# Sharing the chunk recurrence of a state-space mixer between VectorE and GpSimd

## The chip, the cores and the metric

The kernel runs on one core of one Trainium2 chip. A core has the engines TensorE (PE in the profile, its weight loads PEld), VectorE (DVE), ScalarE (ACT), GpSimd (POOL) and SyncE (SP), each with its own queue of instructions; SP issues most DMAs. The metric is the device time of one execution in microseconds. Before the change three runs took 3919.42, 3928.28 and 3929.0 us (median 3928.28).

## The reference, cut to what matters

One layer of an encoder over two sequences (2048 and 1024 tokens, width 1024): input projection, two mixers side by side (an SSD scan, and a diagonal complex state-space model, "S5"), output projection and layer norm, then a mixture of experts. All in 32 bits. The part that matters here is the S5 scan over time:

```python
lam_bar = jnp.exp(lam * step)                       # complex, per group and state
bu = jnp.einsum('blgi,gpi->blgp', ugc, b_bar)
_, states = lax.associative_scan(_diag_recurrence,
    (jnp.broadcast_to(lam_bar, bu.shape), bu), axis=1, reverse=reverse)
y = y + jnp.real(jnp.einsum('blgp,gip->blgi', states, c_out))   # for both directions
```

There are 32 groups of 64 complex states, run in two directions. Also needed is `mod = silu(c) @ w_ada + b_ada`, six vectors of 1024 per sequence, of which the last four are used only after the mixers.

## The kernel before, in words

The kernel is a row of stages. Each stage is a block in which every engine has a program of its own; the engines meet at the end of a block (the barrier's records have line L77), and the next stage starts from there. Inside a block the order is written out by hand, with counting semaphores.

The S5 mixer works in chunks of 16 tokens (128 chunks of the long sequence, 64 of the short one). Three stages follow each other:

- `s5_states_in` computes each chunk's own contribution on TensorE; VectorE copies the sums from PSUM to `C.states` (L1140, L1141). `C.states` is [128 partitions, 128 chunks, 2 (real, imaginary), 2 sequences, 32 columns]: a partition is a state of one of two groups, a column is a pair of groups in one direction.
- `s5_carry` (L1216 to L1236) carries the state from chunk to chunk: state[k] += carry * state[k-1], complex. Each of the 127 steps is four VectorE instructions on all 32 columns: two products into `t1`, `t2` (L1229, L1230) and two additions into `C.states` (L1233, L1234). Steps 1 to 63 treat both sequences (128 numbers per partition in an instruction), steps 64 to 127 only the long one (64 numbers). The loops are unrolled: 9 turns of 7 steps, then 8 turns of 8 steps. Each addition waits for what comes before it; the wait before the first addition is followed by a `nop`, the waits after the two additions are not.
- `s5_outputs` turns the carried states into outputs. Its GpSimd program copies states (`enter`, L1313, L1315), VectorE builds `out_e` (L1339 to L1344), TensorE multiplies.

`s5_carry` is no stage of its own. It is handed to `adapt` (L134) as `beside` and is all that VectorE does in that block. `adapt(..., range(2, 6), ...)` computes four of the six modulation vectors meanwhile: SP loads 16 MB of `w_ada` in eight pieces, TensorE multiplies (L197), ScalarE copies the sums out of PSUM (L187), and GpSimd has one instruction, which adds the bias (L179, 2 partitions x 4096):

```python
pool.wait_ge(b_in, 32)
pool.wait_ge(kept, BANKS)
pool.tensor_tensor(rows[:], rows[:], bias[:], ALU.add).then_inc(added, 1)
```

After it SP stores `mod` (L172) and waits for that store. `Steps` (L86) counts instructions on one semaphore: `done` increments, `wait` waits for what was counted, `then` does both.

Of the kernel before, what the change touches and what calls it, by code (L numbers as in the profile page):

```python
# [14 lines left out]
F32 = mybir.dt.float32  # L15
I32 = mybir.dt.int32
ALU = mybir.AluOpType
# [3 lines left out]
P = 128  # L21
# [23 lines left out]
PAIRS = G5 // 2  # L45
# [85 lines left out]
    S.clear()  # L131


def adapt(nc, C, S, c_all, w_ada, b_ada, mod, kinds, ahead=None, beside=None, beside_loads=None):  # L134

    lo, hi = kinds.start * D, kinds.stop * D
    N = hi - lo
    BANKS = N // WIDE  # L140
    KS = 2 * 2 * D // N
    PIECES = KT // KS
    BUFS = 4
    w = w_ada.rearrange("(p k) n -> p k n", p=P)
    with ExitStack() as ctx:
        sb = lambda n, s: ctx.enter_context(nc.sbuf_tensor(f"ada{lo}_{n}", s, F32))
        ct, cs = sb("ct", [P, 2, KT]), sb("cs", [P, KT, 2])
        wt = sb("wt", [P, BUFS, KS, N])
        rows, bias = sb("rows", [2, N]), sb("bias", [2, N])
        c_in, b_in, act_c, mm, kept, added, out = (S(n) for n in ("c_in", "b_in", "act_c", "mm", "kept", "added", "out"))  # L150
        w_in = [S(f"w_in{j}") for j in range(BUFS)]
        with nc.Block() as block:
            @block.sync
            def _(sp):
                def load(n):
                    sp.dma_start(wt[:, n % BUFS], w[:, n * KS:(n + 1) * KS, lo:hi]).then_inc(w_in[n % BUFS], 16)

                sp.dma_start(ct[:], c_all.rearrange("s (p k) -> p s k", p=P)).then_inc(c_in, 16)
                load(0)
                if beside_loads:  # L160
                    beside_loads(sp)
                for n in range(1, BUFS):
                    load(n)
                for s in range(2):
                    sp.dma_start(bias[s:s + 1, :], b_ada[:, lo:hi]).then_inc(b_in, 16)
                for n in range(BUFS, PIECES):
                    sp.wait_ge(mm, n - BUFS + 1)
                    load(n)
                if ahead:
                    ahead(sp)  # L170
                sp.wait_ge(added, 1)
                sp.dma_start(mod[:, lo:hi], rows[:]).then_inc(out, 16)  # L172
                sp.wait_ge(out, 16)

            @block.gpsimd
            def _(pool):
                pool.wait_ge(b_in, 32)
                pool.wait_ge(kept, BANKS)
                pool.tensor_tensor(rows[:], rows[:], bias[:], ALU.add).then_inc(added, 1)  # L179

            @block.scalar
            def _(act):
                act.wait_ge(c_in, 16)
                act.activation(cs[:], ct[:].rearrange("p s k -> p k s"), ACT.Silu).then_inc(act_c, 1)
                act.wait_ge(mm, PIECES)
                for b in range(BANKS):
                    act.activation(rows[:, b * WIDE:(b + 1) * WIDE], C.bank[b][0:2, :], ACT.Copy).then_inc(kept, 1)  # L187

            @block.tensor
            def _(pe):  # L190
                pe.wait_ge(act_c, 1)
                for n in range(PIECES):
                    pe.wait_ge(w_in[n % BUFS], n // BUFS * 16 + 16)
                    for i in range(KS):
                        k = n * KS + i
                        for b in range(BANKS):
                            mul = pe.matmul(C.bank[b][0:2, :], cs[:, k, :], wt[:, n % BUFS, i, b * WIDE:(b + 1) * WIDE], start=k == 0, stop=k == KT - 1)  # L197
                    mul.then_inc(mm, 1)

            @block.vector  # L200
            def _(dve):
                if beside:
                    beside(dve)
    S.clear()
# [1008 lines left out]
    S.clear()  # L1213


def s5_carry(dve, C, done, t1, t2):  # L1216

    before = 0
    for lo, hi, seqs, unroll in ((1, C_P, 2, 7), (C_P, C_S, 1, 8)):
        by = lambda t: t[:].unsqueeze(2).to_broadcast([P, 2, seqs, 2 * PAIRS])  # L1220
        turns = (hi - lo) // unroll
        assert turns * unroll == hi - lo
        with dve.Fori(0, turns) as t:
            steps = Steps(dve, done, t, 4 * unroll, before)
            for n in range(unroll):
                k = t * unroll + lo + n
                at = lambda n: C.states[:, bass.ds(n, 1), :, 0:seqs, :].rearrange("p k r s n -> p (k r) s n")
                last, here = at(k - 1), at(k)
                steps.done(dve.tensor_tensor(t1[:, :, 0:seqs, :], by(C.carry_re), last, ALU.mult))  # L1229
                steps.done(dve.tensor_tensor(t2[:, ::-1, 0:seqs, :], by(C.carry_im)[:, ::-1], last, ALU.mult))  # L1230
                steps.wait(back=1)
                dve.nop(nofuse=True)
                steps.then(dve.tensor_tensor(here, here, t1[:, :, 0:seqs, :], ALU.add))  # L1233
                steps.then(dve.tensor_tensor(here, here, t2[:, :, 0:seqs, :], ALU.add))  # L1234
            steps.end_turn()
        before += 4 * (hi - lo)  # L1236

# [1053 lines left out]
def encoder(nc, A, out_sample, out_prompt):  # L2291
    def scratch(name, shape, dt=F32):
        return nc.dram_tensor(name, shape, dt, kind="Internal").ap()

    with ExitStack() as ctx:
        C = Kept()
        S = Semaphores(nc, ctx)
# [5 lines left out]
        mod = scratch("mod", [2, 6 * D])  # L2303
# [5 lines left out]
        with ExitStack() as front:  # L2309
            own = lambda n, s: front.enter_context(nc.sbuf_tensor(n, s, F32))  # L2310
            C.power_y = [own(f"power_y{c}", [P, PAIRS, 2, T5 + 1]) for c in range(2)]
            C.power_w = [own(f"power_w{c}", [P, PAIRS, 2, T5]) for c in range(2)]
            C.carry_re, C.carry_im = own("carry_re", [P, 2, 2 * PAIRS]), own("carry_im", [P, 2, 2 * PAIRS])
            C.b_bar = own("b_bar", [P, PAIRS, 2, 2, CH5])
            C.d5_diag = own("d5_diag", [CH5, G5, CH5])
            of_dt = ExitStack()
            C.dt_raw = of_dt.enter_context(nc.sbuf_tensor("dt_raw", [P, NT, 2 * HEADS], F32))
            with ExitStack() as of_w_in:
                C.w_in = of_w_in.enter_context(nc.sbuf_tensor("w_in", [P, KT, IN_COLS], F32))

                def load_w_in(sp):
                    sp.dma_start(C.w_in[:], A["w_in"][0].rearrange("(p k) n -> p k n", p=P)).then_inc(C.w_in_here, 16)

                with ExitStack() as of_tables:
                    load_tables, make_tables = s5_tables(nc, C, S, of_tables, A["s5_lam_re"], A["s5_lam_im"], A["s5_log_step"],
                                                         A["s5_b_re"], A["s5_b_im"], A["s5_d"])
                    adapt(nc, C, S, A["c"], A["w_ada"][0], A["b_ada"], mod, range(0, 2), ahead=load_w_in,
                          beside=make_tables, beside_loads=load_tables)
                project(nc, C, S, A["x"], mod, A["conv_w"], A["conv_b"], zs, u, xb, bc)
            C.dt, C.adt, C.dt_to_end, C.from_start, C.whole = (  # L2330
                of_dt.enter_context(nc.sbuf_tensor(n, [P, NT, 2 * HEADS], F32)) for n in ("dt", "adt", "dt_to_end", "from_start", "whole"))
            decays(nc, C, S, A["ssd_dt_bias"], A["ssd_a_log"])
            with ExitStack() as of_ssd:
                C.h_back = of_ssd.enter_context(nc.sbuf_tensor("h_back", [P, NT + 2, SSD], F32))
                scan_back(nc, C, S, xb)
                scan_forward(nc, C, S, xb, bc, zs, A["ssd_d"], y_ssd)
            of_dt.close()
            C.states = own("states", [P, C_S, 2, 2, 2 * PAIRS])
            turned = scratch("turned", [PAIRS, P, 2 * HALF * C_ALL])
            kernels = scratch("kernels", [3, 2, CH5, (2 * T5 - 1) * CH5])  # L2340
            s5_states_in(nc, C, S, u, turned)
            with ExitStack() as of_carry:
                t1, t2 = (of_carry.enter_context(nc.sbuf_tensor(n, [P, 2, 2, 2 * PAIRS], F32)) for n in ("car_t1", "car_t2"))
                carried = S("carried")
                adapt(nc, C, S, A["c"], A["w_ada"][0], A["b_ada"], mod, range(2, 6), beside=lambda dve: s5_carry(dve, C, carried, t1, t2))
            s5_outputs(nc, C, S, turned, kernels, A["s5_c_re"], A["s5_c_im"], yg)
        C.logits, C.gate = kept("logits", [P, NT, NE]), kept("gate", [P, NT, 2])
        C.blocks_end, C.rank = kept("blocks_end", [P, NE], I32), kept("rank", [P, NBLK], I32)
# [55 lines left out]
```

## Time and profile before

| | us |
|---|---|
| runs, median (lowest to highest) | 3928.28 (3919.42 to 3929.0) |
| profiled execution | 3925.81 |
| its span | 3924.1 |
| TensorE busy in the span | 3296.6 (84%) |
| VectorE | 1486.4 (38%) |
| GpSimd | 766.4 (20%) |
| ScalarE | 584.3 (15%) |
| mean granted TensorE clock | 0.921 |

The span is the profiled execution from its first to its last instruction. Shares are means over stages that have different limits; what this change is worth must be read inside its own stage. Durations of instructions come from that one execution.

### The profile page before, as it was taken

The page shows a single profiled execution, that of the slowest core. Times are in us where ns is not written, and L with a number is a line of the kernel's source. Part 1 is how long each engine was busy: PE and PEld are TensorE (multiplying, and loading weights), DVE is VectorE, ACT ScalarE, POOL GpSimd, SP SyncE. Part 2 cuts the span into 40 slices and gives each one's busy share as a digit, 9 for nine tenths or more (in the row PEclk, how much of TensorE's full clock was granted, in tenths as well). Part 3 has the DMA queues.
Part 4 walks back from the last instruction along what each step waited for, and adds up shares of the span by engine and source line. Part 5 has one row for each costly group of instructions (what it writes and reads, how often), then busy time and mean ns, then how long its engine had stood idle before and what let it go on. Part 6 is the DMA issues. An engine that isn't in the chain of part 4 may idle for free. (4 is left out here: it accounts for less than half of the span.)

```text
span 3924.1 us, 36573 instructions
## 1 busy us (share of the span) xinstructions
PE 3296.6 (84%) x10724; PEld 1677.8 (43%) x10725; DVE 1486.4 (38%) x2556; ACT 584.3 (15%) x1079; POOL 766.4 (20%) x722
## 2 busy tenths in 40 slices
PE   5999999946776780967999966999999999999960
PEld 2444444424554530543554533444444444444430
DVE  4033322535886788632333344111111111111126
ACT  0011111202222210101221110111111111111112
POOL 1000000025664101421222220111111111111117
PEclk8999999967987895988999977999999999999985
DMA  5111011132223240345222214344445435442235
GB/s 219 43 46 62 32 70 48 46 108 79 82 83 104 71 188 10 98 125 204 97 86 101 82 43 166 107 141 148 115 119 161 118 108 159 119 128 43 53 85 209
DMA packets 125150, 402.77 MB, mean 103 GB/s; under 512 B 13240, under 2 KB 43704, under 8 KB 116424
## 3 DMA queue, kind: packets, MB, share of 16 engines
q1 hardware_dynamic: 96560, 297.93, 21.6%
q0 software_dynamic: 18144, 66.07, 7.6%
q10 hardware_dynamic: 10368, 37.75, 2.4%
q8 instruction: 46, 0.75, 0.1%
q14 instruction: 32, 0.26, 0.0%
HBM read 282.68 MB, written 119.03 MB: 102 GB/s over the span
## 5 line engine op out<-in xcount | busy, mean ns | idle before, releaser
L2056 PE MATMUL bank<-wg,exp_ht 128*128 x1008 | 455.0, 594 | 1.2 <-DVE exp_ht L2146 1.2
L2056 PE MATMUL bank<-wu,exp_ht 128*128 x1008 | 453.1, 592 | 0.0
L2074 PE MATMUL bank<-wd,exp_hid_t 128*128 x1008 | 442.9, 592 | 0.9 <-ACT exp_hid_t L2115 0.9
L1606 PE MATMUL bank<-mix_wo,mix_yt 128*128 128x512 f32 x768 | 342.0, 599 | 19.5 <-issue 12.0
L432 PE MATMUL bank<-pro_ht,w_in 128*128 128x512 f32 x768 | 336.6, 593 | 0.0
L432 PE MATMUL bank<-w_in,pro_ht 128*128 128x512 f32 x768 | 336.5, 592 | 0.0
L2003 POOL DMA_INDIRECT v<-exp_out,exp_sink x63 | 101.1, 1604 | 1159.0 <-DVE exp_out L2165 1101.7
L2074 PEld LDWEIGHTS bank<-wd,exp_hid_t 128*128 128x128 f32 x1008 | 191.5, 190 | 241.6 <-issue 241.6
L2157 DVE SCALAR_TENSOR_TENSOR exp_scale<-exp_g,row_gate,exp_scale 128x1024 f32<-128x1024 f32 x63 | 80.9, 1285 | 527.8 <-ACT exp_scale L2121 527.8
L2056 PEld LDWEIGHTS bank<-wg,exp_ht 128*128 128x128 f32 x1008 | 188.0, 192 | 213.6 <-issue 213.6
L2056 PEld LDWEIGHTS bank<-wu,exp_ht 128*128 128x128 f32 x1008 | 187.0, 190 | 211.4 <-issue 211.4
L1606 PEld LDWEIGHTS bank<-mix_wo,mix_yt 128*128 128x128 f32 x768 | 143.4, 191 | 188.2 <-issue 176.6
L432 PEld LDWEIGHTS bank<-pro_ht,w_in 128*128 128x128 f32 x768 | 143.0, 190 | 170.5 <-issue 170.5
L432 PEld LDWEIGHTS bank<-w_in,pro_ht 128*128 128x128 f32 x768 | 142.7, 190 | 163.6 <-issue 163.6
L587 POOL TENSOR_TENSOR bac_xw<-bac_rows,dt_to_end 128x512 f32<-128x512 f32 x24 | 28.0, 1170 | 808.3 <-DMA bac_rows<-xb 808.3
L336 DVE SCALAR_TENSOR_TENSOR pro_acc<-pro_raw,pro_cw,pro_acc 128x512 f32<-128x512 f32 x192 | 141.8, 751 | 5.7
L2164 DVE TENSOR_TENSOR exp_out<-bank,exp_scale 128x512 f32<-128x512 f32 x63 | 43.6, 692 | 252.6 <-PE bank L2074 252.6
L2106 ACT ACTIVATE exp_ht<-bank 128x512 f32<-128x512 f32 x63 | 37.7, 598 | 632.1 <-PE bank L2029 632.1
L305 DVE TENSOR_SCALAR pro_ht<-bank,pro_scale,pro_shift 128x512 f32<-128x512 f32 x48 | 38.7, 810 | 211.5 <-PE bank L384 211.4
L2146 DVE COPY exp_ht<-bank 128x512 f32<-128x512 f32 x63 | 43.6, 692 | 196.8 <-PE bank L2033 196.8
L1382 PE MATMUL bank<-out_e,out_bs 64*16 64x256 f32 x256 | 33.8, 408 | 97.9 <-DVE out_e L1344 95.2
L2152 DVE TENSOR_TENSOR exp_hid<-exp_silu,bank 128x512 f32<-128x512 f32 x63 | 43.4, 689 | 175.7 <-PE bank L2056 175.7
(390 smaller groups left out, 4181.6 us busy)
## 6 DMA issues: line engine op xcount, KB each, us to landing
wg<-in_w_gate SPq DMA_DIRECT2D x16, 2048.0 KB, 7.8
wu<-in_w_up SPq DMA_DIRECT2D x16, 2048.0 KB, 9.5
wd<-in_w_down SPq DMA_DIRECT2D x16, 2048.0 KB, 8.7
ada_wt<-in_w_ada SPq DMA_DIRECT2D x12, 2048.0 KB, 11.7
pro_xt<-in_x SPq DMA_DIRECT2D x6, 2048.0 KB
mix_xt<-in_x SPq DMA_DIRECT2D x6, 2048.0 KB, 12.8
v<-mix_kept_v ACTq DMA_DIRECT2D x24, 512.0 KB, 2.6
h<-mix_h ACTq DMA_DIRECT2D x24, 512.0 KB, 2.6
```

The source lines that it names most:

```text
L305: dve.tensor_scalar(ht[:, m % 2, k, :], turned[k % 2][:, :], scale[:, s, k:k + 1], shift[:, s, k:k + 1], ALU.mult, ALU.add).then_inc(h_rea ...
L336: tap = dve.scalar_tensor_tensor(out=acc[:, n % 2, :], in0=x_k, scalar=cw[:, c, k:k + 1], in1=acc[:, n % 2, :], op0=ALU.mult, op1=ALU.add)
L432: mul = pe.matmul(ring[o % RING][:, :], left, right, start=k == 0, stop=k == KT - 1)
L1606: mul = pe.matmul(C.bank[2 + 2 * (a % 2) + q][:, :], yt[:, j, k, a * P:(a + 1) * P], wo[:, k, q * WIDE:(q + 1) * WIDE], start=k == 0, stop ...
L2003: pool.indirect_dma_start(out=v_dram, out_offset=bass.IndirectOffsetOnAxis(ap=sink[:, j:j + 1], axis=0), in_=out[:, j, :], in_offset=None, ...
L2056: mul = pe.matmul(bank[:, :], ht[:, j, k, :], flat(of[:, bass.ds(e % 2, 1), k * DE:(k + 1) * DE]), start=k == 0, stop=k == KT - 1)
L2074: mul = pe.matmul(bank[:, :], hid_t[:, j, k, :], flat(wd[:, bass.ds(e % 2, 1), k * D + q * WIDE:k * D + (q + 1) * WIDE]), start=k == 0, st ...
L2106: act.activation(ht[:, j, 0:4, :].rearrange("p k n -> p (k n)"), x0[:, :], ACT.Copy).then_inc(taken0, 1)
L2146: dve.tensor_copy(ht[:, j, 4:KT, :].rearrange("p k n -> p (k n)"), x1[:, :]).then_inc(taken1, 1)
L2152: dve.tensor_tensor(hid[:], silu[:], up_b[:, :], ALU.mult).then_inc(hid_done, 1)
L2157: dve.scalar_tensor_tensor(out=scale[:], in0=g2[:, 1, :], scalar=C.row_gate[:, 1, one(b)], in1=scale[:], op0=ALU.mult, op1=ALU.add).then_i ...
L2164: dve.tensor_tensor(out[:, j, 0:WIDE], out0[:, :], scale[:, 0:WIDE], ALU.mult).then_inc(out0_read, 1)
```

## The change

The 32 columns are divided. VectorE keeps columns 0 to 19, GpSimd takes columns 20 to 31 in a loop of the same form, with scratch tiles and a semaphore of its own; no column depends on another. GpSimd runs its loop in `adapt` ahead of the bias addition, by a new argument `beside_pool`. In both loops every wait is now followed by a `nop`, three in a step where there was one. Steps, turns and order are the same. Per instruction VectorE now has 80 numbers per partition (then 40) and GpSimd 48 (then 24).

```diff
@@ adapt
             @block.gpsimd
             def _(pool):
+                if beside_pool:
+                    beside_pool(pool)
                 pool.wait_ge(b_in, 32)
                 pool.wait_ge(kept, BANKS)
                 pool.tensor_tensor(rows[:], rows[:], bias[:], ALU.add).then_inc(added, 1)
@@ s5_carry
-def s5_carry(dve, C, done, t1, t2):
+def s5_carry(eng, C, done, t1, t2, cols):
...
-        by = lambda t: t[:].unsqueeze(2).to_broadcast([P, 2, seqs, 2 * PAIRS])
+        by = lambda t: t[:, :, cols].unsqueeze(2).to_broadcast([P, 2, seqs, cols.stop - cols.start])
...
+            def settle(back=0):
+                steps.wait(back=back)
+                eng.nop(nofuse=True)
+
...
-                steps.done(dve.tensor_tensor(t1[:, :, 0:seqs, :], by(C.carry_re), last, ALU.mult))
-                steps.done(dve.tensor_tensor(t2[:, ::-1, 0:seqs, :], by(C.carry_im)[:, ::-1], last, ALU.mult))
-                steps.wait(back=1)
-                dve.nop(nofuse=True)
-                steps.then(dve.tensor_tensor(here, here, t1[:, :, 0:seqs, :], ALU.add))
-                steps.then(dve.tensor_tensor(here, here, t2[:, :, 0:seqs, :], ALU.add))
+                steps.done(eng.tensor_tensor(t1[:, :, 0:seqs, :], by(C.carry_re), last, ALU.mult))
+                steps.done(eng.tensor_tensor(t2[:, ::-1, 0:seqs, :], by(C.carry_im)[:, ::-1], last, ALU.mult))
+                settle(1)
+                steps.done(eng.tensor_tensor(here, here, t1[:, :, 0:seqs, :], ALU.add))
+                settle()
+                steps.done(eng.tensor_tensor(here, here, t2[:, :, 0:seqs, :], ALU.add))
+                settle()
@@ encoder
-                t1, t2 = (of_carry.enter_context(nc.sbuf_tensor(n, [P, 2, 2, 2 * PAIRS], F32)) for n in ("car_t1", "car_t2"))
-                carried = S("carried")
-                adapt(..., range(2, 6), beside=lambda dve: s5_carry(dve, C, carried, t1, t2))
+                first, rest = slice(0, 20), slice(20, 2 * PAIRS)
+                (t1, t2), (p1, p2) = ([of_carry.enter_context(nc.sbuf_tensor(f"car_{n}{i}", [P, 2, 2, cols.stop - cols.start], F32)) for i in range(2)]
+                                      for n, cols in (("t", first), ("p", rest)))
+                carried, pool_carried = S("carried"), S("pool_carried")
+                adapt(..., range(2, 6),
+                      beside=lambda dve: s5_carry(dve, C, carried, t1, t2, first),
+                      beside_pool=lambda pool: s5_carry(pool, C, pool_carried, p1, p2, rest))
```

## Rows read from the trace of the kernel before

**Rows 1.** Busy time by stretch around the stage (columns named in its first line).
```profile
core 0: us, PE busy (x) PEld busy (x) DVE busy (x) ACT busy (x) POOL busy (x), PEclk, DMA share, GB/s
1405.00:1475.00 70.00, 56.61 (x128) 10.95 (x128) 61.87 (x228) 5.42 (x10) 0.72 (x1) 0.92 0.59 241
1475.00:1556.00 81.00, 0.00 (x0) 0.00 (x0) 66.67 (x281) 0.00 (x0) 8.07 (x1) 0.50 0.00 1
```
**Rows 2.** Waits, 1400 to 1570 us: waiter, releaser: total us, times, longest.
```profile
PE bank L1382 <- DVE out_e L1344: 95.2, 1, 95.2
```
**Rows 3.** Timeline, both sequences: start us, duration us, instruction, idle before it.
```profile
1405.69 0.29 DVE L1229 TENSOR_TENSOR car_t<-carry_re,states 128x128 f32<-128x128 f32 x1 [1.63 <-PEq L77]
...
1406.86 0.29 DVE L1229 TENSOR_TENSOR car_t<-carry_re,states 128x128 f32<-128x128 f32 x1
1407.07 0.28 DVE L1230 TENSOR_TENSOR car_t<-carry_im,states 128x128 f32<-128x128 f32 x1
1407.37 0.29 DVE L1233 TENSOR_TENSOR states<-states,car_t 128x128 f32 x1
...
1408.02 0.29 DVE L1229 TENSOR_TENSOR car_t<-carry_re,states 128x128 f32<-128x128 f32 x1
```
**Rows 4.** Timeline, long sequence alone: one step, then the turn of the loop.
```profile
1546.29 0.22 DVE L1229 TENSOR_TENSOR car_t<-carry_re,states 128x64 f32<-128x64 f32 x1
1546.43 0.22 DVE L1230 TENSOR_TENSOR car_t<-carry_im,states 128x64 f32<-128x64 f32 x1
1546.72 0.23 DVE L1233 TENSOR_TENSOR states<-states,car_t 128x64 f32 x1
1546.98 0.23 DVE L1234 TENSOR_TENSOR states<-states,car_t 128x64 f32 x1
1547.76 0.23 DVE L1229 TENSOR_TENSOR car_t<-carry_re,states 128x64 f32<-128x64 f32 x1 [0.55 <-DVE states L1234]
```
**Rows 5.** Timeline: the bias addition on GpSimd in the middle of VectorE's loop.
```profile
1474.28 8.79 POOL L179 TENSOR_TENSOR ada_rows<-ada_rows,ada_bias 2x4096 f32<-2x4096 f32 x1 [91.61 <-ACTq L152]
1474.34 8.88 DVE L1234 TENSOR_TENSOR states<-states,car_t 128x128 f32 x1
1483.10 0.25 SPq L172 DMA_DIRECT2D mod<-ada_rows  x1
```
**Rows 6.** Timeline: the stage's end and the next one's start.
```profile
1555.12 0.23 DVE L1234 TENSOR_TENSOR states<-states,car_t 128x64 f32 x1
1556.80 0.33 SPq L1275 DMA_DIRECT2D out_c<-in_s_c_re  x1
1558.14 0.41 POOL L1302 COPY out_bs<-b_bar 128x64 f32<-128x64 f32 x2
1560.24 0.74 POOL L1302 COPY out_bs<-b_bar 128x64 f32<-128x64 f32 x1
```
**Rows 7.** Groups by shape, GpSimd's first bias addition: busy us, mean ns, idle before.
```profile
L179 POOL TENSOR_TENSOR ada_rows<-ada_rows,ada_bias 2x2048 f32<-2x2048 f32 x1 | 4.5, 4527 | 41.5 <-ACTq L152 41.5
```
**Rows 8.** Timeline, forward scan: GpSimd beside VectorE and alone, ScalarE ahead of it.
```profile
1002.82 1.90 POOL L701 TENSOR_TENSOR fwd_sums_f<-le,adt 128x1024 f32<-128x1024 f32 x1
1002.97 2.03 DVE L893 TENSOR_SCALAR fwd_y<-fwd_y,fwd_root 128x512 f32<-128x512 f32 x1 [1.94 <-POOL fwd_root L723]
1011.03 1.04 POOL L710 TENSOR_TENSOR fwd_skip<-fwd_rows,fwd_d 128x512 f32<-128x512 f32 x1
1012.03 1.89 POOL L715 TENSOR_TENSOR fwd_weight_b<-ge,dt 128x1024 f32<-128x1024 f32 x1
1015.74 0.19 ACT L811 ACTIVATION_READ_ACCUMULATOR fwd_square<-fwd_y 128x1 f32 x1
1016.08 0.19 POOL L721 TENSOR_SCALAR fwd_root<-fwd_total 128x1 f32<-128x1 f32 x1 [2.16 <-ACT fwd_square L811]
1016.36 0.55 POOL L723 TENSOR_TENSOR fwd_root<-fwd_root,minus_half 128x1 f32<-128x1 f32 x1
```
**Rows 9.** DMAs by line, 1380 to 1570 us: KB each, median us to landing.
```profile
ada_ct<-in_c SPq DMA_DIRECT2D x1, 8.0 KB, 1.8
```

More of the change, by code:

```diff
@@ L131, in constants, with adapt @@
     S.clear()
-def adapt(nc, C, S, c_all, w_ada, b_ada, mod, kinds, ahead=None, beside=None, beside_loads=None):
+def adapt(nc, C, S, c_all, w_ada, b_ada, mod, kinds, ahead=None, beside=None, beside_loads=None, beside_pool=None):
     lo, hi = kinds.start * D, kinds.stop * D
@@ L1213, in s5_states_in @@
     S.clear()
-def s5_carry(dve, C, done, t1, t2):
+def s5_carry(eng, C, done, t1, t2, cols):
     before = 0
     for lo, hi, seqs, unroll in ((1, C_P, 2, 7), (C_P, C_S, 1, 8)):
-        by = lambda t: t[:].unsqueeze(2).to_broadcast([P, 2, seqs, 2 * PAIRS])
+        by = lambda t: t[:, :, cols].unsqueeze(2).to_broadcast([P, 2, seqs, cols.stop - cols.start])
         turns = (hi - lo) // unroll
         assert turns * unroll == hi - lo
-        with dve.Fori(0, turns) as t:
-            steps = Steps(dve, done, t, 4 * unroll, before)
+        with eng.Fori(0, turns) as t:
+            steps = Steps(eng, done, t, 4 * unroll, before)
+            def settle(back=0):
+                steps.wait(back=back)
+                eng.nop(nofuse=True)
             for n in range(unroll):
                 k = t * unroll + lo + n
-                at = lambda n: C.states[:, bass.ds(n, 1), :, 0:seqs, :].rearrange("p k r s n -> p (k r) s n")
+                at = lambda n: C.states[:, bass.ds(n, 1), :, 0:seqs, cols].rearrange("p k r s n -> p (k r) s n")
                 last, here = at(k - 1), at(k)
-                steps.done(dve.tensor_tensor(t1[:, :, 0:seqs, :], by(C.carry_re), last, ALU.mult))
-                steps.done(dve.tensor_tensor(t2[:, ::-1, 0:seqs, :], by(C.carry_im)[:, ::-1], last, ALU.mult))
-                steps.wait(back=1)
-                dve.nop(nofuse=True)
-                steps.then(dve.tensor_tensor(here, here, t1[:, :, 0:seqs, :], ALU.add))
-                steps.then(dve.tensor_tensor(here, here, t2[:, :, 0:seqs, :], ALU.add))
+                steps.done(eng.tensor_tensor(t1[:, :, 0:seqs, :], by(C.carry_re), last, ALU.mult))
[5 more added lines that the diff above has]
+                settle()
             steps.end_turn()
@@ L2342, in encoder @@
             with ExitStack() as of_carry:
-                t1, t2 = (of_carry.enter_context(nc.sbuf_tensor(n, [P, 2, 2, 2 * PAIRS], F32)) for n in ("car_t1", "car_t2"))
-                carried = S("carried")
-                adapt(nc, C, S, A["c"], A["w_ada"][0], A["b_ada"], mod, range(2, 6), beside=lambda dve: s5_carry(dve, C, carried, t1, t2))
+                first, rest = slice(0, 20), slice(20, 2 * PAIRS)
+                (t1, t2), (p1, p2) = ([of_carry.enter_context(nc.sbuf_tensor(f"car_{n}{i}", [P, 2, 2, cols.stop - cols.start], F32)) for i in range(2)]
+                                      for n, cols in (("t", first), ("p", rest)))
+                carried, pool_carried = S("carried"), S("pool_carried")
+                adapt(nc, C, S, A["c"], A["w_ada"][0], A["b_ada"], mod, range(2, 6),
+                      beside=lambda dve: s5_carry(dve, C, carried, t1, t2, first),
+                      beside_pool=lambda pool: s5_carry(pool, C, pool_carried, p1, p2, rest))
             s5_outputs(nc, C, S, turned, kernels, A["s5_c_re"], A["s5_c_im"], yg)
```

## The prediction

> **What bounds the kernel now.** The chain of waits that ended last on the page reaches back only through the last stage, so I went to the stage itself. First view: busy time by stretch. The stage has two halves [rows 1]. To about 1475 us TensorE multiplies `w_ada` and VectorE runs the recurrence; from 1475 to 1556 us TensorE and ScalarE have nothing and no DMA runs, and VectorE's loop is all that is left. Second view: the waits. TensorE's first product of the next stage had waited 95.2 us, for VectorE [rows 2]. Third view: the timeline at the stage's end. The last addition ends at 1555.35, and the next stage's first record stands at 1556.80, 1.45 us later [rows 6]. So the time from 1405.69 to 1555.35, 149.7 us, is on the path, and whichever engine ends this stage sets its length. What must be asked: how long is VectorE's loop, how long is GpSimd's, what stands behind GpSimd's, and do the two loops disturb each other.
>
> How the 149.7 us are made: a step with both sequences is 1.16 us [rows 3] (instructions of 0.29, the second product starts 0.21 after the first, the first addition 0.30 after that, the two additions take 0.65), with the long one alone 0.95 (0.14 + 0.29 + 0.26 + 0.26) [rows 4]. 63 x 1.16 + 64 x 0.95 = 133.9. A turn of the loop costs 0.55 of idleness where 0.03 is usual, so 0.5 more; 17 turns are 8.5. One addition took 8.88 instead of 0.29, 8.6 more [rows 5]. Sum 151.0, within 1.3 of the trace. The additions are short against their fixed part: halving the numbers (128 to 64) takes 0.21 off a step, 3.2 ns a number.
>
> **VectorE's part.** With 80 numbers a step is 0.95 + 16 x 0.0032 = 1.00, with 40 it is 0.87. 63 x 1.00 + 64 x 0.87 + 8.5 = 127.2. Two waits a step now have a `nop` behind them. Its price: the wait with a nop lets the first addition start 0.21 to 0.22 after the first product's end, the wait without one lets the second start 0.03 after the first's [rows 3, 4], so at most 0.18; at least nothing, as issuing may be what spaces the first addition. GpSimd starts 0.15 after ScalarE's end across a wait with a nop, and 0.09 after its own end across one without [rows 8], so 0.06, and I take that: 254 x 0.06 = 15, range 0 to 46. VectorE alone: 142, range 127 to 173. The 8.6 of the bias addition go from its loop, since that now comes behind GpSimd's loop.
>
> **GpSimd's part.** No row shows a small two-input product or sum there. From above: the bias additions took 4.53 us for 2048 numbers [rows 7] and 8.79 for 4096 [rows 5], so 2.08 ns a number and 0.27 fixed: 0.37 for 48 numbers, 0.32 for 24. From below: 1.04 for 512 and 1.89 for 1024 with a broadcast input, 1.66 ns and 0.19 fixed, so 0.27 and 0.23; one number takes 0.19 [rows 8]. I take the middle, 0.32 and 0.27; a copy of 64 numbers with four dimensions, about 0.2 (two in 0.41) [rows 6], says that short rows alone are not dear. Queued instructions start 0.04 before their predecessor's recorded end (1011.03 + 1.04 against 1012.03) [rows 8].
>
> A step on GpSimd: second product 0.28 after the first, first addition 0.28 after that (the first product is long settled: 0.32 + 0.15 < 0.56); then 0.32 + 0.15 to the second addition and 0.32 + 0.15 to the next step. That is 1.50 with both sequences and, with 0.27, 0.23 + 0.23 + 0.42 + 0.42 = 1.30 after. 63 x 1.50 + 64 x 1.30 = 177.7, and 17 turns at VectorE's 0.5 are 8.5: 186.2 alone. Bounds: 0.19 each with 0.09 after a wait gives 0.15 + 0.15 + 0.28 + 0.28 = 0.86 a step, 118 in all; 0.37 and 0.32 with 0.15 + 0.12 after a wait (the dearer nop) give 0.66 + 1.28 = 1.94 and 0.56 + 1.18 = 1.74, 242 in all.
>
> **What they cost each other.** A row of the path shows it: VectorE's addition that started 0.06 after GpSimd's bias addition ended 0.15 after it, 8.88 us for 0.29 [rows 5]. The scan shows the same: VectorE's scaling, begun 0.15 into a 1.90 us product on GpSimd, ends at 1005.00, behind that product's end at 1004.72 [rows 8]. The other way a copy of 64 numbers on GpSimd takes 0.74 beside VectorE's products, about 0.2 without [rows 6]. So the two take turns. VectorE needs its turn for the numbers alone, about 1.0 ns each (0.29 against 0.22 for 64 more), 0.08 then 0.04. Behind GpSimd's two waits a step there is a gap of 0.15 in which VectorE's turn fits for nothing; between the queued ones it pushes GpSimd back. Four turns a step would be 63 x 0.32 + 64 x 0.16 = 30; I take two of the four, 15. Bounds: 0, and at worst a whole VectorE instruction (0.24, then 0.20) before each of GpSimd's, 63 x 0.96 + 64 x 0.80 = 112. GpSimd's loop: 201. VectorE is delayed more (each of its instructions may find GpSimd's 0.32 running), but has 59 us of room to 201.
>
> The Trainium skill (SBUF — State Buffer, "Who interferes with whom") has this as a rule: a VectorE instruction with two inputs in SBUF and a GpSimd instruction that reads SBUF exclude each other for the whole instruction. The trace agrees, with the 8.88 us above. All eight instructions of a step are of that kind; taken to the letter, fixed parts included, the rule leads to the first rival below, and were there no such rule the 15 us would be missing from the sum.
>
> **What stands behind GpSimd's loop.** The bias addition, hidden before in the middle, now starts when the loop ends: 0.1 + 8.79 [rows 5]. Then SP's store of `mod`, 0.25 to issue, and its landing; the nearest is a small load, 1.8 [rows 9]: 2.0 together. 10.9 in all, at least 8.8, and at most 14. Nothing else waits for it: TensorE and ScalarE are through at 1475 and the loads need nothing of GpSimd, whose queue was idle for 91.6 us [rows 5]. The next stage's `enter` copies need all columns either way. TensorE is idle from 1475 on, at a granted 0.50, which is its level of 1.2 GHz [rows 1], and stays so longer; it starts the next stage as cold as before, so I count nothing (a colder start than cold is not to be seen in a row). One semaphore more to clear: under 0.1.
>
> **Sum.** The stage: 201 + 10.9 = 212 instead of 149.7, so +62.6. Own time of the profiled execution 3925.8 (span 3924.1 and 1.7 around it) becomes 3988; the median of the runs is 2.5 above it, which gives 3991.
>
> **The rivals.**
> - *Serial work.* Each engine's instruction waits for the whole of the other's, fixed part too, with dear nops, or short rows of 12 numbers cost GpSimd half as much again. For it: 0.74 for a copy of about 0.2. Against: VectorE's blocked addition needed only 0.15 after the release. GpSimd's loop 186 + 112 = 298, or 1.5 x 186 = 279; stage 290 to 309, so 4069 to 4087.
> - *VectorE becomes the bound through its nops.* If GpSimd's instructions are near 0.2 (loop 118 to 150) and a nop costs 0.18, VectorE needs 173 and with the collisions some 10 to 20 more: 3962 to 3972. For it: the 0.21 after a wait with a nop in both loops. Against: it needs the cheap end on the one engine and the dear end on the other.
> - *Faster.* GpSimd's small instructions at the fixed cost of 0.19 and cheap waits: its loop is 118 + 15 = 133, and VectorE's 127 with free nops ends within that. With 10.9 behind it the stage is 144: 3923, and with no pushing back 129 or VectorE's 127: 3908. It decides at a loop of 149.7 - 10.9 = 138.8, or 1.03 us a step with turns taken off; four instructions and two waits (0.15 each) leave 0.19 for each instruction. For it: 0.19 for a one-number instruction. Against: both fits put 48 numbers at 0.27 or more.
>
> **Chances.** The forecast's mechanism (GpSimd's loop sets the end, taking turns) 0.67, with 3950 to 4045 as its own range; serial work or dear rows 0.18; VectorE by its nops 0.08; faster or none 0.07. A change under 0.3% (12 us) can't be told from none here. The last rival falls half on each side of that: faster 0.04, the same 0.03, to which comes 0.02 for a GpSimd loop between 127 and 151 us with the mechanism of the forecast: the same 0.05. Slower 0.91. Range 3942 to 4085: it leaves out the gains and all but the very serial end.
>
> **What would show it.** GpSimd's small instructions at 0.27 to 0.37 without a collision; its step at 1.4 to 1.8 us, then 1.2 to 1.5; VectorE's loop ending before GpSimd's, some of its instructions at 0.4 to 0.6 instead of 0.24; no 8.88 us addition; the bias addition right behind GpSimd's last step, about 8.8, and the next stage 3.5 us after it. The prediction fails if GpSimd's loop is under 139 us, or if VectorE's ends last.

## The result, and the profile after

The changed kernel takes 3966.27 us (median of 4 runs, 3960.29 to 3969.86) against 3928.23: slower, ratio 1.0100 (95% interval 1.0080 to 1.0121). In a later set of runs it was 3968.16 against 3925.92, ratio 1.0111 (1.0096 to 1.0125). Forecast was 3991: the right sign, the right engine at the stage's end, and a loss 1.65 times too large. The profiled execution took 3963.12 us (before 3925.81), its span is:

```profile
span 3961.4 us, 38286 instructions
PE 3295.2 (83%) x10724; PEld 1677.6 (42%) x10725; DVE 1489.3 (38%) x2556; ACT 584.2 (15%) x1079; POOL 895.6 (23%) x1230
```

GpSimd has 508 instructions more (4 x 127). VectorE has as many as before and is as long busy, with fewer numbers in each: each takes longer than it does without GpSimd's loop (e2 below). By stretch (first half, the rest of GpSimd's loop, what stands behind it), as in [rows 1]:

```profile
core 0: us, PE busy (x) PEld busy (x) DVE busy (x) ACT busy (x) POOL busy (x), PEclk, DMA share, GB/s
1406.00:1476.00 70.00, 56.56 (x128) 10.97 (x128) 55.46 (x211) 5.39 (x10) 52.77 (x187) 0.92 0.59 241
1476.00:1583.00 107.00, 0.00 (x0) 0.00 (x0) 75.62 (x297) 0.00 (x0) 75.24 (x320) 0.50 0.00 0
1583.00:1598.00 15.00, 0.00 (x0) 0.00 (x0) 0.00 (x0) 1.15 (x1) 10.18 (x3) 0.50 0.02 5
```

The stretch without TensorE has grown from 81 to about 122 us, and its last 15 have neither TensorE nor VectorE in them. The waits say who is late: TensorE's first product of the next stage waited 95.2 us before [rows 2], now

```profile
PE bank L1390 <- DVE out_e L1352: 134.6, 1, 134.6
```

39.4 more; the profiled execution is 37.3 longer, so all of the loss is in this stage. What follows the stage took 2364.5 us, before 2367.3: the longer idle time of TensorE, at a granted 0.50 in both, cost nothing afterwards. The timeline at the stage's end, where [rows 6] had VectorE last and 1.45 us to the next stage:

```profile
1572.74 0.28 DVE L1241 TENSOR_TENSOR states<-states,car_t 128x40 f32 x1
...
1583.15 0.23 POOL L1241 TENSOR_TENSOR states<-states,car_p 128x24 f32 x1 [0.15 <-POOL states L1239]
1583.74 8.79 POOL L181 TENSOR_TENSOR ada_rows<-ada_rows,ada_bias 2x4096 f32<-2x4096 f32 x1 [0.35 <-POOL states L1241]
1592.56 0.25 SPq L172 DMA_DIRECT2D mod<-ada_rows  x1
1596.84 0.33 SPq L1283 DMA_DIRECT2D out_c<-in_s_c_re  x1
```

VectorE ends at 1573.02, GpSimd at 1583.38; then the bias addition, nobody beside it, then 4.3 us for the store and the barrier. GpSimd's loop began at 1406.20: 177.2 us. A step of both sequences in the middle of a turn, beside [rows 3]:

```profile
1409.02 0.28 POOL L1236 TENSOR_TENSOR car_p<-carry_re,states 128x48 f32<-128x48 f32 x1 [0.15 <-POOL states L1241]
1409.07 0.33 DVE L1236 TENSOR_TENSOR car_t<-carry_re,states 128x80 f32<-128x80 f32 x1
1409.26 0.28 POOL L1237 TENSOR_TENSOR car_p<-carry_im,states 128x48 f32<-128x48 f32 x1
1409.32 0.32 DVE L1237 TENSOR_TENSOR car_t<-carry_im,states 128x80 f32<-128x80 f32 x1
1409.55 0.29 POOL L1239 TENSOR_TENSOR states<-states,car_p 128x48 f32 x1
1409.61 0.33 DVE L1239 TENSOR_TENSOR states<-states,car_t 128x80 f32 x1
1409.99 0.28 POOL L1241 TENSOR_TENSOR states<-states,car_p 128x48 f32 x1 [0.15 <-POOL states L1239]
1410.04 0.33 DVE L1241 TENSOR_TENSOR states<-states,car_t 128x80 f32 x1
1410.42 0.28 POOL L1236 TENSOR_TENSOR car_p<-carry_re,states 128x48 f32<-128x48 f32 x1 [0.15 <-POOL states L1241]
```

GpSimd's step is 1.40: 0.24 and 0.29 to the queued instructions, then twice an instruction and 0.15. VectorE goes in step with it here, each instruction starting 0.05 behind GpSimd's and taking 0.33 where 0.24 is its own time (e2). It isn't always so: with both sequences VectorE's steps change between 1.14, out of step, and 1.41, in step (median 1.30); with the long one alone nearly all are 1.25 like GpSimd's. Out of step it can be VectorE that is ahead, and then GpSimd's instructions are the stretched ones:

```profile
1418.24 0.24 DVE L1239 TENSOR_TENSOR states<-states,car_t 128x80 f32 x1
1418.32 0.30 POOL L1237 TENSOR_TENSOR car_p<-carry_im,states 128x48 f32<-128x48 f32 x1
1418.58 0.24 DVE L1241 TENSOR_TENSOR states<-states,car_t 128x80 f32 x1
1418.61 0.35 POOL L1239 TENSOR_TENSOR states<-states,car_p 128x48 f32 x1
```

Counted over the whole loop: 42 of VectorE's 508 instructions start while none of GpSimd's runs, and none of them takes more than 0.244; the other 466 take 0.30 (80 numbers, 0.24 alone) and 0.27 (40 numbers, 0.20 alone) on average, 0.38 at most. Of GpSimd's 252 instructions of 48 numbers, 78 start while none of VectorE's runs and take 0.288 at most; the other 174 take 0.30 on average, 0.38 at most. So only an instruction that starts while the other engine's is running is held up, and VectorE's nearly always start so.

### The profile page after: what moved, and what is told of

Read it like the earlier page. It is cut to its first block and busy times, and to the rows that moved or that the text cites. A ratio compares the mean times of both kernels' runs of the same rounds, so it can differ in the third digit from the quotient of the medians.

```text
span 3961.4 us, 38286 instructions
## 1 busy us (share of the span) xinstructions
PE 3295.2 (83%) x10724; PEld 1677.6 (42%) x10725; DVE 1489.3 (38%) x2556; ACT 584.2 (15%) x1079; POOL 895.6 (23%) x1230
```

## The experiments

The theory after the two traces (A): GpSimd's loop is as long as its own instructions and waits; it ends the stage, with the bias addition behind it; VectorE is slowed but early. The rivals: taking turns makes GpSimd's loop long, the nops are to blame, or the tail is the whole loss. "Loop" is from an engine's first to its last record of the recurrence.

| | ratio to before (95%) | GpSimd's loop, us | VectorE's loop, us |
|---|---|---|---|
| before (own profile) | 1 | none | 149.7 |
| changed | 1.0100 (1.0080 to 1.0121) | 177.2 | 166.8 |
| e1, GpSimd alone | one run | 175.7 | none |
| e2, VectorE's 20 columns alone | one run | none | 152.7 |
| e3, changed, bias on TensorE | 1.0075 (1.0058 to 1.0092) | 177.3 | 166.9 |
| e4, before with nops | 1.0053 (1.0036 to 1.0069) | none | 166.9 |
| e5, before, bias on TensorE | 0.9979 (0.9970 to 0.9989) | none | 141.0 |
| e6, division by sequence | 0.9971 (0.9959 to 0.9983) | 101.0 | 136.6 |
| e7, changed, lean VectorE | 1.0099 (1.0081 to 1.0116) | 178.8 | 134.4 |
| e8, 28 and 4 columns | 1.0060 (1.0045 to 1.0076) | 158.1 | 158.2 |
| e9, e6 with fewer turns | 0.9966 (0.9952 to 0.9979) | 101.2 | 132.4 |
| e10, e5 with fewer turns | 0.9961 (0.9950 to 0.9973) | none | 137.4 |
| e11, changed again | 1.0111 (1.0096 to 1.0125) | 177.1 | 166.8 |

**e1, GpSimd's loop alone.**
```diff
-                      beside=lambda dve: s5_carry(dve, C, carried, t1, t2, first),
+                      beside=None,
```


> The changed kernel with VectorE's loop left out (columns 0 to 19 aren't carried from chunk to chunk). Theory A, GpSimd's loop is as long as its own instructions and waits and VectorE pushes it back by next to nothing: its steps stay at 1.41 and 1.25 us, the loop at 174 to 177 us (177.2 with VectorE beside it), the stage and the kernel lose under 4 us, profiled time 3959 to 3966. Rival B, taking turns is what makes it long (the forecast had 15 us of it): the loop falls to about 162 us, kernel about 3950. Rival C, whole instructions wait for each other: under 150 us.

The loop is 175.7 us, 1.5 less than beside VectorE. Its groups by shape (busy us, mean ns, idle before):

```profile
L1237 POOL TENSOR_TENSOR car_p<-carry_im,states 128x48 f32<-128x48 f32 x63 | 18.0, 286 | 0.0
L1237 POOL TENSOR_TENSOR car_p<-carry_im,states 128x24 f32<-128x24 f32 x64 | 15.1, 236 | 0.0
```
Beside VectorE the same groups read:
```profile
L1237 POOL TENSOR_TENSOR car_p<-carry_im,states 128x48 f32<-128x48 f32 x63 | 18.3, 291 | 0.0
L1237 POOL TENSOR_TENSOR car_p<-carry_im,states 128x24 f32<-128x24 f32 x64 | 15.1, 236 | 0.0
```

So collisions cost GpSimd next to nothing in this kernel; rivals B and C are out. The kernel's one time, 3969.99, is no shorter than the changed one's.

**e2, VectorE's 20 columns alone.**
```diff
-                      beside_pool=lambda pool: s5_carry(pool, C, pool_carried, p1, p2, rest))
+                      beside_pool=None)
```


> The changed kernel with GpSimd's loop left out (columns 20 to 31 aren't carried); the bias addition is back in the middle. VectorE's 20 columns with three nops a step, alone. If a nop costs 0.06 us as forecast: loop 142 + 8.6 for the bias addition = 151 us. From the unlocked steps seen beside GpSimd (1.15 and 1.02 to 1.14 us): 63 x 1.15 + 64 x 1.02 + 8.5 + 8.6 = 155 us. If a nop costs 0.18: 182 us. Kernel 3927 to 3932 in the first two. Lockstep with GpSimd is shown if the loop is at least 10 us shorter than the 167 us beside GpSimd.

152.7 us, 8.5 of it again the bias addition in the middle: 144.2 of its own. Beside GpSimd it took 166.8, so 22.6 us are GpSimd's doing. VectorE's additions (second one, by shape), alone and then beside GpSimd:

```profile
L1241 DVE TENSOR_TENSOR states<-states,car_t 128x80 f32 x63 | 15.3, 242 | 6.5
L1241 DVE TENSOR_TENSOR states<-states,car_t 128x40 f32 x64 | 12.8, 200 | 6.9 <-DVE states L1239 0.4
```
```profile
L1241 DVE TENSOR_TENSOR states<-states,car_t 128x80 f32 x63 | 18.6, 295 | 6.6
L1241 DVE TENSOR_TENSOR states<-states,car_t 128x40 f32 x64 | 17.9, 280 | 6.9 <-DVE states L1239 0.3
```

0.05 and 0.08 more each. That is a good deal less than a whole GpSimd instruction (0.29 or 0.24), and nearly all of it falls on VectorE.

**e3, the changed kernel with the bias on TensorE.**
```diff
+                if on_pe:
+                    pe.wait_ge(b_in, 32)
+                    for b in range(BANKS):
+                        mul = pe.matmul(C.bank[b][0:2, :], C.ones[0:1, 0:2], bias[0:1, b * WIDE:(b + 1) * WIDE], start=False, stop=True)
+                    mul.then_inc(mm, 1)
```
(GpSimd's addition goes, ScalarE's copy waits for one more count, SP's store for the copies.)

> The changed kernel with the bias of these four vectors added by TensorE (one product of a row of ones with the bias row behind each bank's sum) so that nothing stands behind GpSimd's loop. Theory A, the exposed tail is 12 us (0.36 wait, 8.79 addition, 2.9 store and its landing): kernel 3954 (-12), next stage 1.5 us after GpSimd's last step. Rival, the store's wait or the barrier grows with something else: less than 9 us won. A rival for the whole change, that the tail is all of the loss: then it would come out at 3928.

The timeline at the end:
```profile
1586.19 0.23 POOL L1248 TENSOR_TENSOR states<-states,car_p 128x24 f32 x1 [0.15 <-POOL states L1246]
1588.39 0.33 SPq L1290 DMA_DIRECT2D out_c<-in_s_c_re  x1
```
From GpSimd's end (1586.42) to the next stage it is now 2.0 us, where it was 13.5: the tail is worth 11.5. The ratios, 1.0100 or 1.0111 against 1.0075, say 10 to 14 us, though the interval of 1.0075 overlaps with that of 1.0100. The trace shows it, and it is less than a third of the loss; the rest is the loop.

**e4, the nops alone.**
```diff
                 steps.then(dve.tensor_tensor(here, here, t1[:, :, 0:seqs, :], ALU.add))
+                dve.nop(nofuse=True)
                 steps.then(dve.tensor_tensor(here, here, t2[:, :, 0:seqs, :], ALU.add))
+                dve.nop(nofuse=True)
```


> The kernel before, all 32 columns on VectorE, with a nop behind the two waits of each step that had none (254 nops more). Forecast 0.06 us each: +15, 3943. From the changed kernel's unlocked steps (1.15 against 1.00 fitted for 80 numbers, 0.075 each): +19, 3947. Dear nop, 0.18 each as the gap after the first wait could be read: +46, 3974. Free: 3928.

The loop grew by 17.2 us, 0.068 a nop; a step of 64 numbers went from 0.95 to 1.09. The wait with a nop before the first addition looked like 0.18 [rows 3, 4]; a nop behind each of the other two waits is under half of that.

**e7, the changed kernel without VectorE's new nops.**
```diff
             def settle(back=0):
                 steps.wait(back=back)
-                eng.nop(nofuse=True)
+                if back or not lean:
+                    eng.nop(nofuse=True)
```


> The changed kernel without VectorE's two new nops a step (GpSimd keeps its own). Theory A, GpSimd's loop ends the stage: GpSimd's loop 176 to 179 us, kernel the same as the changed one (ratio 1.010 to the kernel before); VectorE's loop 5 to 18 us shorter than 166.8. Rival, VectorE's nops are part of the loss: kernel faster than the changed one by over 5 us.

VectorE's loop fell by 32 us, more than the 17 that its nops cost and more than the 5 to 18 expected, and the kernel did not move: 1.0099. So VectorE was never the bound. It still pays something: alone and without the nops it would take 144.2 - 17.2 = 127, an estimate from e2 and e4, and it takes 134.4. GpSimd's loop is 178.8, 3.1 more than alone; one of its groups:

```profile
L1242 POOL TENSOR_TENSOR states<-states,car_p 128x48 f32 x63 | 19.6, 312 | 9.7 <-POOL states L1240 9.5
```
The drop is measured. My reading of it, not tried by itself, is that VectorE's step with nops was so like GpSimd's in form that it stayed in step, and without them it slips past.

**e8, 28 columns on VectorE, 4 on GpSimd** (`slice(0, 28), slice(28, 2 * PAIRS)`).

> The changed kernel with 28 columns on VectorE and 4 on GpSimd (16, then 8 numbers). Theory A, GpSimd's step is mostly fixed: 1.20 and 1.14 us by the slope from 48 to 24 numbers, loop 155 us, 22 less than with 12 columns, with the 12 us tail behind it; VectorE's 112 and 56 numbers with nops take 155 alone and 165 to 175 beside GpSimd, so either may be last: kernel 3945 to 3953 (ratio 1.0045 to 1.0065). Rival, a share this small comes out even: ratio 1.000.

```profile
L1236 POOL TENSOR_TENSOR car_p<-carry_re,states 128x16 f32<-128x16 f32 x63 | 13.7, 217 | 35.9 <-POOLq L77 23.0 <-POOL states L1241 10.9
L1237 POOL TENSOR_TENSOR car_p<-carry_im,states 128x16 f32<-128x16 f32 x63 | 20.2, 320 | 0.0
L1236 POOL TENSOR_TENSOR car_p<-carry_re,states 128x8 f32<-128x8 f32 x64 | 12.9, 202 | 12.8 <-POOL states L1241 11.7
```

With a third of the numbers GpSimd's undisturbed instructions are 0.22 and 0.20 instead of 0.29 and 0.24, and the loop is still 158 us, longer than the whole recurrence on VectorE. Both engines end it together (VectorE's loop is 158.2), and with both sequences the second product, which starts just behind VectorE's, takes 0.32: here GpSimd is held up too. That explains little of the 158 us: the first addition starts 0.29 behind the second product either way, and GpSimd's quickest steps of 16 numbers are 1.21 where 1.24 is usual, so at most some 2 us. No division by columns wins in this form: every share has 127 steps, and a GpSimd step costs 1.15 us with almost nothing in it. GpSimd's loop without its nops was not run.

**e5, the kernel before with the bias on TensorE** (the edit of e3).

> The kernel before (all 32 columns on VectorE) with the bias of the four vectors added by TensorE, so that GpSimd does nothing in this stage. If the 8.88 us addition was VectorE locked out by GpSimd's 8.79 us, the loop falls from 149.7 to 141.1 us and the kernel by 8.6 us, 0.22% (ratio 0.9978). Rival: the long record was something else (a stall of VectorE's own, the profiler): the loop stays at 149.7 and the ratio at 1.

The loop is 141.0, without a long record, and the ratio 0.9979: the 8.88 us addition [rows 5] was VectorE held up by GpSimd, on the path, in the kernel before. TensorE's products for the bias end at 1478.9, 67 us before VectorE's loop, so they cost nothing. This version beats both.

**e6, the same work divided by sequence.** VectorE has all columns of the long sequence (127 steps), GpSimd those of the short one (63 steps), bias on TensorE, no new nops on VectorE.
```diff
-                at = lambda n: C.states[:, bass.ds(n, 1), :, 0:seqs, cols].rearrange("p k r s n -> p (k r) s n")
+                at = lambda n: C.states[:, bass.ds(n, 1), :, seq:seq + 1, :].rearrange("p k r s n -> p (k r) s n")
...
+    run(1, C_P, 7, 0)
+    if seq == 0:
+        run(C_P, C_S, 8, 4 * (C_P - 1))
```


> Same work divided another way, bias on TensorE: VectorE runs all 32 columns of the long sequence (127 steps of 64 numbers, nops as in the kernel before), GpSimd the short one (63 steps of 64 numbers, three nops). GpSimd: 0.31 us an instruction, 1.48 a step, 97 us in all, far from the end. VectorE alone would take 127 x 0.95 + 8.5 = 129 us. Theory A, VectorE falls into step with GpSimd while both run: it loses 10 to 15 us, loop 141, no better than VectorE alone with the bias on TensorE (ratio 0.9978). If it is in full lockstep for 97 us: loop 163, slower than before (ratio 1.003). Rival, they hardly disturb each other: loop 130, ratio 0.995.

VectorE's loop is 136.6, between the 141 of theory A and the 130 of its rival: 4.4 better than alone (e5), where 12 would be without collisions (129). GpSimd's loop is 101.0 where 97 was expected. The kernel is at 0.9971; against e5's 0.9979 the intervals overlap.

**e9 and e10, fewer turns.** VectorE's 17 turns become 7 (3 of 21 steps, 4 of 16), with (e9) and without (e10) the division. The edit of e10; e9 puts the same numbers into VectorE's calls of `run`:
```diff
-    for lo, hi, seqs, unroll in ((1, C_P, 2, 7), (C_P, C_S, 1, 8)):
+    for lo, hi, seqs, unroll in ((1, C_P, 2, 21), (C_P, C_S, 1, 16)):
```


> The split by sequence with VectorE's loop unrolled further: 3 turns of 21 steps and 4 of 16, 7 turns instead of 17 (GpSimd's 9 turns of 7 as they were). A turn costs VectorE 0.5 us: loop 136.6 - 5 = 131.6, ratio to the kernel before 0.9958. Rival: longer bodies cost what the turns save, as the code has to be fetched: ratio 0.997.

> The kernel before (VectorE alone) with the bias on TensorE and 7 turns instead of 17: loop 141.0 - 5 = 136, ratio 0.9966. If the division by sequence is worth something of its own, this stays about 4 us behind the same unrolling with the division; if not, they are equal.

Each loop is about 4 us shorter (132.4 from 136.6, 137.4 from 141.0), where 5 was expected. In the times that gain isn't clear of the noise: the intervals of e9 and e6 overlap, and so, barely, do those of e10 and e5. The expected lead of the division is there in the loops (5 us) but not in the times: 3909.56 (3906.23 to 3918.02) against 3911.02 (3904.55 to 3913.36), and by the ratios, 0.9966 and 0.9961, it is e10 that is ahead, with overlapping intervals. The best that I have is either, 15 to 16 us under the kernel before; e10 is the simpler one, with no second engine in the recurrence. Whether the division still wins a little stays open.

**e11, the changed kernel again.**

> The changed kernel unchanged, on the chip and beside the kernel before of this call, to put the experiments on one scale: ratio 1.0095 to 1.0105, GpSimd's loop 177 us, 13.5 us from its last step to the next stage.

The loop (177.1) and the 13.5 us to the next stage (1581.07 to 1594.53) came again to a tenth; the ratio, 1.0111, just above what I expected.

## Why the prediction was right, and where it was off

*What bounds the stage* held: the engine that ends it sets its length, and all of the change is there (39.4 of wait for 37.3 of time).

*VectorE's part* held. Alone it takes 144.2 (forecast 142), a nop 0.068 (0.06), and the long addition left its loop.

*GpSimd's part* was mis-sized by 10.5: 186.2 alone was forecast and 175.7 measured (e1). The instructions take 0.286 and 0.235, not 0.32 and 0.27. My dear end came from the bias additions of two partitions, with 0.27 of fixed time [rows 5, 7]; the forward scan's rows gave 0.27 and 0.23 [rows 8] and were nearly right. The rows held the answer: the instructions of 128 partitions with several dimensions were the nearer kind. The 0.15 after a wait with a nop was exact, as was the form of the step: 0.24 + 0.29 + 0.44 + 0.43 = 1.40. A turn cost GpSimd 0.4, where 0.5 was taken.

*What they cost each other* is the step that failed: 15 us of push-back on GpSimd were forecast, 1.5 measured. That they hinder each other was right, but nearly the whole of it fell on VectorE, 22.6 us, which had room. The rows that I read, one GpSimd instruction of 8.79 us and a GpSimd copy stretched from 0.2 to 0.74 beside VectorE instructions of 0.8, are of long instructions. With short ones in step a GpSimd instruction starts before VectorE's record has ended (1409.26 against 1409.07 + 0.33) and isn't longer for it. What I left out is who starts first: in step it is GpSimd, and VectorE, 0.05 behind, is stretched; out of step it can be the other way (the rows at 1418, and e8), and a GpSimd loop that always started second might have paid more. That wasn't tried.

The rule of the Trainium skill (SBUF — State Buffer, "Who interferes with whom"), that the two exclude each other for the whole instruction, stands up in e5, where the long addition goes with GpSimd's work. Read to the letter, fixed parts included, it isn't borne out for short ones: the two records, 0.28 and 0.24 us long when undisturbed, pass within 0.38 us.

*What stands behind GpSimd's loop*: 10.9 forecast; 13.5 us lie between its end and the next stage where VectorE's end had 1.45, so 12.0, of which e3 takes away 11.5. Of the miss 0.3 is the wait ahead of the addition (0.36 for 0.1), and 0.8 lies behind it: 4.3 us from its end to the next stage, where 3.5 was forecast.

Together: the forecast's terms, 186.2 + 15 + 10.9 - 149.7, give +62.4 (the +62.6 of the prediction is a slip of 0.2 that changes nothing) and became, from GpSimd's start to the next stage against the same in the kernel before, 190.6 - 151.1 = +39.5: 10.5 less for the instructions and turns, 13.5 less for the push-back, 1.1 more for the tail. Outside the stage the profiled executions differ by 2.2 the other way. The two large errors add up; only the 1.1 of the tail goes against them.

The rivals: *serial work* is refuted by e1. *VectorE by its nops* is refuted by e7. *Faster* needed a GpSimd step of 1.03; it is 1.40 and 1.25, and even 8 numbers take 1.15 (e8). By the prediction's own form of a step, 1.03 leaves 0.20 for an instruction and not 0.19.

Of the signs named, GpSimd's steps (1.40, then 1.25), VectorE's earlier end, the missing long addition and the bias addition right behind the loop came as forecast. Two did not: GpSimd's instructions of 24 numbers are shorter than 0.27, and no VectorE instruction reaches 0.4.

## What to carry to other kernels

A chain of small dependent steps is made of fixed costs and waits; giving a second engine part of each step's numbers leaves it every one of the steps, at its own and here higher price (with three nops each, 1.25 us for 24 numbers on GpSimd against 1.02 for 40 on VectorE alone), so price the second engine's chain alone before anything else. If such work must be divided, divide the steps (here by sequence, 63 against 127; it took 4 to 5 us off the loop, too little to show in the times), and look at what already stands on the second engine's queue. And read the longest record of a short instruction's group: the 8.88 us among additions of 0.29 was worth more than the division, and a few products on an engine with time to spare removed it.

## What was not expected of the hardware

- Two loops of like form on VectorE and GpSimd went in step for most of their length, and nearly all of the cost was VectorE's: 166.8 us against 144.2 alone, while GpSimd had 177.2 against 175.7. Taking 17 us of nops out of VectorE's loop made it 32 us shorter.
- Of two short instructions on these engines the one that starts second can be stretched, whichever engine it is on: VectorE's of 80 numbers from 0.24 to 0.33 in step, GpSimd's of 48 from 0.28 to 0.35 at 1418.61, GpSimd's second product of 16 from 0.22 to 0.32 (e8).
- A small two-input instruction on GpSimd is 0.20 us for 8 numbers a partition, 0.22 for 16, 0.24 for 24, 0.29 for 48: about 0.18 and 2.1 ns a number. VectorE's are 0.20 for 40 and 0.24 for 80, about 0.16 and 1.05 ns.
- A nop behind a wait costs VectorE 0.068 us; a turn of a loop costs it 0.4 to 0.5.
